# A layer with 16384 gathered experts: eleven launches of a loop body become one unrolled program, and the V rows are gathered by token

## The diff under test

The program is written out for all tiles, with one barrier after the setup and one at the end. Steps s = 0 to 11 take the place of the runs: step s holds the front of tile s, the U rows of tile s-1, the V rows of tile s-2 and the tail of tile s-3. A step has 68 slots, U rows stand in slots 4 to 67, V rows in slots 4 to 63, and the last eight V rows of a tile in slots 0 to 3 of the next step. Semaphores count on through the program, so no buffer needs to be copied for the next run; the rows after the mixer go out to memory (`h1`) and come back two steps later. There are ten buffers in the ring.

V is gathered by token: a gather takes one token's 128 picks, one to each partition, with numbers from a column of the transposed table `idxT`. The sum over picks then runs along the partitions, which is what a matmul sums over. The weights (transposed, `wT`) are spread by DVE into `vst`, for four tokens at a time: 128x32 matrices that are zero but for one column. TensorE multiplies such a matrix with the token's rows; the token's sum lands in one row of a group of 32 rows of `YB`, the other 31 rows get zero added. Tokens that follow each other belong to different groups of 32, and the matmuls of two tokens alternate. All V rows go this way; the additions on DVE and the diagonal matrices on ACT are gone.

The dots read the tokens' vectors from PSUM (`XN`, two banks, written by ACT at the start of a step). Since PSUM has eight banks, the attention scores and outputs now pass through one bank each (`BB`). The mask products and the products of line 519 move from POOL to DVE, so that POOL issues gathers and nothing else. Attention covers exactly the blocks of keys that exist, where before loops padded to four or eight blocks.

```diff
-RING = 8
-AHEAD = 3
-DIAGS = 4
-PER_SLOT = 2
+RING = 10
+QUAD = 32
+VST = 4
+SLOTS = 68
+HEAD = 4
+OVER = 2 * HEAD
...
-def on_tensor(k):
...
+def token(t, n):
+    q = quads_of(t)
+    return QUAD * (n % q) + n // q
...
+def v_tokens(t, s):
+    n = rows_of(t)
+    if t == LAST:
+        return (HEAD, 0, n) if s == t + 2 else (0, n, n)
+    return (HEAD, 0, n - OVER) if s == t + 2 else (0, n - OVER, n)
...
+    XN = psum("xn", D)
...
# GpSimd
-    for s in range(len(plan)):
-        for name in plan[s]:
-            next_part(name)
-        if peer:
-            for kind, k in sched.order[s]:
...
+    for s in range(STEPS):
+        for own in GATHERS[s]:
+            for e in own:
+                kind, i, k = e
+                n, r = NUMBER[e], NUMBER[e] % RING
...
+                if n >= RING:
+                    pool.wait_ge(consumed[r], n // RING)
+                where = idx[i % 2][:, k:k + 1] if kind == "u" else \
+                    idxT[i % 3][:, token(i, k):token(i, k) + 1]
...
# ScalarE
-                act.activation(diag[0:peer, m % DIAGS, 0:peer], ident[0:peer, 0:peer], ACT.Copy,
-                               scale=wgt[0:peer, k:k + 1]).then_inc(S["diag_ready"], 1)
...
+    def rows(i):
+        act.wait_ge(*till("xn_ready", i))
+        if i >= 1:
+            wait_used(act, "u", i - 1, u_picks(i - 1) - 1)
+        act.activation(XN[:, 0:512], an[:, 0:512], ACT.Copy)
+        act.activation(XN[:, 512:D], an[:, 512:D], ACT.Copy).then_inc(S["xn_loaded"], 1)
...
# TensorE
-                        last = pe.matmul(YB[g][0:peer, :], diag[0:peer, m % DIAGS, 0:peer],
-                                         ring[0:peer, r, 512 * g:512 * g + 512],
...
+    def weighted(i, tokens):
...
+        for g in range(2):
+            for n in tokens:
+                r = NUMBER["v", i, n] % RING
+                j = n % q
+                slot = (at("vst_ready", i, 0) + n // q) % VST
+                last = pe.matmul(YB[g][QUAD * j:QUAD * j + QUAD, :], vst[:, slot, j, :],
+                                 ring[:, r, 512 * g:512 * g + 512],
+                                 start=(n // q == 0), stop=(n // q == n_tok // q - 1))
+                if g == 1:
+                    last.then_inc(consumed[r], 1)
...
# VectorE
-                v.scalar_tensor_tensor(out=h_c[0:peer, :], in0=row, scalar=wgt[0:peer, k:k + 1],
-                                       in1=h_c[0:peer, :], op0=ALU.mult, op1=ALU.add)\
...
+    def stationary(i, m):
...
+        v.tensor_tensor(vst[:, n % VST, 0:q, :], bcast(columns, QUAD),
+                        over(unit[:, QUAD - 1 - m:2 * QUAD - 1 - m], q), ALU.mult)\
+            .then_inc(S["vst_ready"], 1)
...
-                v.tensor_tensor_reduce(out=row, in0=row, in1=xn_c[0:peer, :], scale=1.0, scalar=0.0,
+        v.tensor_tensor_reduce(out=ring[:, r, :], in0=ring[:, r, :], in1=XN[:], scale=1.0, scalar=0.0,
...
-        body(front=(0, P, 0, False), blocks=1, plan=[FIRST_PLAN])
-        body(front=(1, P, 1, False), peer=P, blocks=2)
-        with nc.Fori(2, TILES // 2) as i:
-            body(front=(i, P, i, False), peer=P, tail=(i - 2, P, False), blocks=TILES // 2)
...
```

More of the change, by code:

```diff
@@ new lines, with count, at, plan_front @@
+prefix_loaded past_loaded prompt_stored stored past_k_tr past_kT lf_past_ready x_clear x_twice
+proj_done out_even out_odd dve_step act_step
+const_loaded setup_pe setup_ev setup_pool pool_setup dve_setup setup_loaded
+""".split()
+def count(name, i):
+    n = STAGE_ENDS[name]
+    return n if isinstance(n, int) else n(i)
+def at(name, i, v=None):
+    return sum(count(name, j) for j in range(i)) + (count(name, i) if v is None else v)
+def plan_front():
+    plan = [[] for _ in range(SLOTS)]
+    def put(name, *slots):
+        for s in slots:
+            plan[s].append(name)
+    put("wt", 0, 1, 2)
+    put("idx_turn", 0, 1)
+    put("rows", 0)
+    put("norm_mix", 0, 1, 2)
+    put("fox_past", 1, 2, 3)
+    for j in range(6):
+        put(f"conv_in{j}", 3 + j)
+    put("h2_sum", 3)
+    put("tail_norm", 4, 5, 6)
+    for g in range(3):
+        put(f"conv{g}", 6 + 2 * g, 7 + 2 * g, 8 + 2 * g)
+    put("ba_g", 9)
+    put("fox_v1", 10)
+    put("gates", 11, 12)
+    for j in range(4):
+        put(f"gate{j}", 11 + j)
+    put("gdn", 12, 13, 14, 15, 16)
+    put("proj0", 15, 16)
+    put("proj1", 16, 17)
+    put("fox_v0", 16)
+    put("fox_k0", 17)
+    put("fox_k1", 18)
+    put("tail_fin", 18, 19, 20)
+    put("fox_q0", 19)
+    put("fox_q1", 20)
+    put("fox_keys", 20, 21)
+    put("g", 21)
+    put("silu_g", 22)
+    s = 22
+    put("inv0", s, s + 1)
+    for l in range(1, LEVELS):
+        put(f"inv{l}", s + 2 * l - 1, s + 2 * l, s + 2 * l + 1)
+    put("h1_back", 24)
+    s += 2 * LEVELS
+    for h in range(HB):
+        t = 22 + 2 * h
+        put(f"fox_s{h}", t, t + 1, t + 2)
+        put(f"fox_o{h}", t + 3, t + 4, t + 5)
+    put("state", s, s + 2, s + 3, s + 4, s + 5)
+    put("gdn_norm", s + 6, s + 7)
+    s = 42
+    put("fox_norm", s, s + 1)
+    put("mix_turn", s + 2, s + 3)
+    s = 46
+    for j in range(4):
+        put(f"out{j}", s + (2 * j) // 3, s + (2 * j) // 3 + 1)
+    s = 49
+    put("norm_ffn", s, s + 1, s + 2, s + 3)
+    s = 52
+    for j in range(HP):
+        put(f"wq{j}", s + j)
+        if j % 2:
+            put(f"scores{j // 2}", s + j)
+            put(f"halves{j - 1}", s + j + 1)
+            put(f"halves{j}", s + j + 2)
+            put(f"pairs{j // 2}", s + j + 3)
+    put("load_x", 60)
+    put("pick_gate", *range(62, 68))
+    return plan
@@ L286, in _ @@
                 rows = lambda a, w: a.rearrange("(o d) -> o d", o=1).to_broadcast([P, w])
+                sp.dma_start(x[:], t["x_prompt"][0][0:P, :]).then_inc(S["x_loaded"], 16)
+                for n in range(WRING):
+                    load_piece(sp, n)
                 loads = [
```

2263 lines of the change are left out of this document (1126 added, 1137 removed).

## What the kernel has to compute

```python
def layer(h, p, ...):
    a = rmsnorm(h, norm_mix); z = a @ w_in
    o_a = gdn_mixer(...)          # carries a state from tile to tile
    o_b = fox_mixer(...)          # attends to all keys so far
    h = h + concatenate([o_a, o_b]) @ w_out
    h = h + peer(rmsnorm(h, norm_ffn), peer_wq, peer_keys, peer_u, peer_v)
    gate = sigmoid(rmsnorm(h, norm_ple) @ w_ple_gate)
    return h + (p @ w_ple_proj) * gate

def block(xb):                    # peer(), per 128 tokens
    q = xb @ w_q;  s = einsum('thcd,cnd->thcn', q, keys32)
    ...                           # two top-16 of 128, top-16 of their 256 sums
    e = i1 * N_KEYS + i2          # 8 heads x 16 = 128 experts for each token
    a = einsum('thkd,td->thk', u_tab[e], xb)
    wgt = softmax(cv) * gelu(a)
    return einsum('thk,thkd->td', wgt, v_tab[e])
```

## The kernel as it stood

| what | value |
|---|---|
| median of the runs | 4379.45 us (4377.17 to 4383.8) |
| the profiled execution's own time | 4385.39 us |
| its span, first to last instruction | 4383.6 us |
| PE busy | 2950.1 us (67%) |
| DVE busy | 3325.8 us (76%) |
| POOL busy | 2723.0 us (62%) |
| ACT busy | 854.8 us (19%) |
| DMA moved | 1454.21 MB, a mean of 332 GB/s |
| granted TensorE clock, mean | 0.828 of full |

### Profiler output for the unedited kernel

How to read it: one execution, slowest core, us unless ns; L and a number is a source line. 1 busy time by engine, 2 the same in 40 slices (tenths; PEclk the granted TensorE clock), 3 DMA queues, 4 the chain that set the end, 5 groups by cost and what they waited for, 6 DMA issues and landing times. The chain is left out here.

```text
span 4383.6 us, 39840 instructions
## 1 busy us (share of the span) xinstructions
PE 2950.1 (67%) x12882; PEld 2000.8 (46%) x12882; DVE 3325.8 (76%) x6429; ACT 854.8 (19%) x1663; POOL 2723.0 (62%) x2350
## 2 busy tenths in 40 slices
PE   6736566765777666776588577867578575756456
PEld 5634353543455444554365345545355344534222
DVE  3487878777977888687878887687868795787764
ACT  2112111311122112221122112221122112211111
POOL 1046766587657756676657766676657664686574
PEclk9878787977888788988898798888788787878778
DMA  5269998989899998999898989999898989999896
GB/s 181 92 247 358 338 381 312 406 305 361 335 372 350 342 392 322 379 320 378 303 393 327 357 344 359 360 325 376 316 403 306 366 339 267 375 318 362 276 387 241
DMA packets 388059, 1454.21 MB, mean 332 GB/s; under 512 B 64528, under 2 KB 67536, under 8 KB 353296
## 3 DMA queue, kind: packets, MB, share of 16 engines
q0 software_dynamic: 313344, 1140.99, 70.4%
q1 hardware_dynamic: 73200, 305.92, 18.1%
q10 hardware_dynamic: 1312, 4.72, 0.3%
HBM read 1441.69 MB, written 9.51 MB: 331 GB/s over the span
## 5 line engine op out<-in xcount | busy, mean ns | idle before, releaser
L491 POOL DMA_INDIRECT ring<-peer_u,idx_c x1061 | 1292.9, 1219 | 791.9 <-DVE dots L1432 415.6
L1432 DVE CUSTOM_DVE_ANT_0 ring<-ring,xn_c 128x1024 f32<-128x1024 f32 x1088 | 1333.0, 1241 | 497.3 <-DMA ring<-peer_u,idx_c 447.0
L1039 PE MATMUL bank<-ring,diag 128*128 128x512 f32 x1920 | 1172.6, 748 | 795.5 <-DMA ring<-peer_v,idx_c 709.8
L491 POOL DMA_INDIRECT ring<-peer_v,idx_c x1088 | 1223.2, 1124 | 580.5 <-issue 275.1
L1039 PEld LDWEIGHTS bank<-ring,diag 128*128 128x128 f32 x1920 | 413.0, 233 | 1335.2 <-DMA ring<-peer_v,idx_c 894.0
L1440 DVE SCALAR_TENSOR_TENSOR h_c<-ring,wgt,h_c 128x1024 f32<-128x1024 f32 x608 | 807.2, 1328 | 215.6 <-DMA ring<-peer_v,idx_c 206.5
L803 PEld LDWEIGHTS bank<-aT,wring 128*128 128x128 f32 x4608 | 566.7, 203 | 118.6 <-issue 41.4
L803 PE MATMUL bank<-aT,wring 128*128 128x128 f32 x4608 | 572.8, 287 | 64.8 <-DVE aT L1077 27.0
L807 PE MATMUL bank<-wring,aT 128*128 128x256 f32 (+1 forms) x1440 | 348.6, 400 | 32.5 <-DVEq L1314 15.2
L807 PEld LDWEIGHTS bank<-wring,aT 128*128 128x128 f32 x1440 | 288.6, 203 | 107.8 <-issue 61.8
L759 ACT ACTIVATE diag<-ident,wgt 128x128 f32<-128x128 f32 x480 | 179.1, 393 | 373.0 <-PE bank L1039 287.2
(11 more groups left out here) (264 smaller groups left out, 3097.1 us busy)
## 6 DMA issues: line engine op xcount, KB each, us to landing
wring<-w_pieces SPq DMA_DIRECT2D x252, 1024.0 KB, 8.3
wring<-w_pieces SPq DMA_DIRECT2D x18, 1056.0 KB, 8.5
ring<-peer_v,idx_c POOLq DMA_INDIRECT x1088, 6.4
ring<-peer_u,idx_c POOLq DMA_INDIRECT x1061, 6.8
wring<-w_pieces SPq DMA_DIRECT2D x18, 512.0 KB, 6.9
x<-x_prompt SPq DMA_DIRECT2D x8, 512.0 KB, 4.4
out_y_prompt<-arena ACTq DMA_DIRECT2D x8, 512.0 KB, 8.9
out_k_prompt<-kst SPq DMA_DIRECT2D x8, 256.0 KB, 8.7
```

The lines of the kernel that those rows point to most:

```text
L491: pool.indirect_dma_start(out=ring[0:rows, n % RING, :], out_offset=None, in_=t["peer_" + kind], in_offset=bass.IndirectOffsetOnAxis(ap=id ...
L1039: last = pe.matmul(YB[g][0:peer, :], diag[0:peer, m % DIAGS, 0:peer], ring[0:peer, r, 512 * g:512 * g + 512], start=(m == 0), stop=(m == l ...
L1432: v.tensor_tensor_reduce(out=row, in0=row, in1=xn_c[0:peer, :], scale=1.0, scalar=0.0, op0=ALU.mult, op1=ALU.add, accum_out=dots[0:peer, k ...
```

## Expected

DMA at 412 GB/s was the floor, with POOL's gathers holding the middle below it. Full steps of 412+15+8+5 = 440 us, with the other steps and the end, summed to 4049, stated as 4045 us; range 3830 to 4400.

## Measured

The edit saved 7.4% of the run time.

The changed kernel takes 4060.78 us (median of 4 runs, 4056.03 to 4062.07). The kernel before, run on the same chip, takes 4381.62; the ratio is 0.9264 (95% interval 0.9248 to 0.928). The prediction was 4045, its range 3830 to 4400. The mean DMA rate rose from 332 to 360 GB/s, and the granted clock of TensorE from 0.828 to 0.874.

A forecast was written before the change was run, and what follows sets the result against it.

The forecast's parts named there:

- POOL as the limit of the middle: Attention and inverse slots: gathers fall to 0.94 + 0.30 us, POOL stops limiting; at most 37 us a step.
- The second stretch: The 160 us of attention and inverse in a run of the kernel before, at 316 GB/s.
- its sign: Attention and inverse slots at 390 to 412 GB/s would show that POOL was the limit there.
- The choice of experts: Slots 54 to 67: DVE needs 95 us against 77 of DMA and sets the pace; 15 us a step lost.
- the start: Start of a step: new dots wait for XN, weights and front; 8 us lost, between 0 and 25.
- the prediction's sign: DVE over 95% and DMA under 350 GB/s for some 95 us before each step's end: choice of experts sets the pace.
- Waits in the middle: Waits between engines mid-step, TensorE's V rows standing behind each slot's other matmuls: 5 us, bounds 0 and 35.
- the prediction's own sign of being wrong: Steps 3 to 8 differing from 440 us by more than 25, or step 1 taking a full step's time.
- Pairs beside each other: TensorE's V matmuls of two tokens in different column groups overlap: 110 us a step instead of 220.
- DMA full throughout: Rival: the ring also covers step starts and the choice of experts; 3792 us, chance 0.17.
- The middle as slow as now: Rival: waits between engines, not POOL, hold the attention stretch; a step takes 470 us, 4255 in all; chance 0.19.
- TensorE as the bound: Rival: matmuls of two tokens don't overlap, a step takes 500 us; 4465 us in all, slower; chance 0.14.

The follow-up runs named there:

- longer gathers: The changed kernel with the tokens' vectors that the dots read (XN) in SBUF instead of PSUM: 4099.73 us, ratio 0.9374 to the kernel before.
- the run with additions in SBUF: The changed kernel with XN in SBUF and a two-SBUF-input addition after 75 of a tile's 128 dots: 4264.27 us, ratio 0.9745 to the kernel before.
- the run without both: The changed kernel with the convolution's last rows turned by TensorE, so 512 B packets replace 4 B ones and SP doesn't wait before the weights: 4013.39 us.
- both edits: The changed kernel with U rows eight picks forward, V rows four slots back, and the convolution's last rows turned by TensorE: 3939.71 us, ratio 0.9018.
- the run by fours: The changed kernel with TensorE taking V rows of four tokens every second slot instead of two in every slot: 4567.95 us, ratio 1.0436.

## Afterwards

### Why the prediction was right, and where its steps were not

**The sum.** POOL's timeline has the first gather of the program, the first V row of the sample and the last gather, which answer to the earlier trace rows:

```profile
267.63 1.11 POOL L674 DMA_INDIRECT ring<-peer_u,idx  x1 [256.10 <-DVE gate L1643]
...
3914.97 0.94 POOL L674 DMA_INDIRECT ring<-peer_v,idxT  x1 [0.87 <-PE ybank L1218]
...
4012.28 0.94 POOL L674 DMA_INDIRECT ring<-peer_v,idxT  x1 [0.30 <-issue]
```

| term | predicted | measured |
|---|---|---|
| step 0, to the first gather | 258 | 268 |
| step 1, to the writing of XN | 325 | 311 |
| step 2 | 417 | 413 |
| steps 3 to 8 | 2640 | 2664 |
| step 9 | 265 | 259 |
| step 10 | 99 | 97 |
| from the last gather to the end | 45 | 48 |

No term is off by more than 24 us, and the errors partly cancel. The frame of the sum held: a step is its bytes at 412 GB/s plus what a few places lose. Where those places are was told less well.

**POOL as the limit of the middle: not shown by the runs, and left open.** The prediction said "The second stretch is short because of POOL". The gathers did become short, as it said, and its sign (390 to 412 GB/s in the attention slots) came with 393; but the change took several things away at once, so the sign can't tell POOL from the others. Put back, longer gathers cost 48 us, the additions 188 (68 of it in step 1), two buffers 97. That is in sum about the gain of 322 us, but such prices need not add. In the attention slots these edits leave 378, 388 and 377 GB/s, and gathers and additions together 385: nothing that was put back comes near 316.

That doesn't clear POOL, for none of the runs puts back its load of that stretch. These are its gathers in the kernel before, from 2330 to 2490 us:

```profile
L491 POOL DMA_INDIRECT ring<-peer_u,idx_c x48 | 59.4, 1238 | 18.4 <-issue 12.8 <-DVE dots L1432 5.3
L491 POOL DMA_INDIRECT ring<-peer_v,idx_c x48 | 52.5, 1095 | 23.6 <-issue 13.4 <-PE bank L1039 10.2
```

They took 1238 and 1095 ns, against 1052 and 1040 in the same slots of the run with additions in SBUF. With the 0.30 us between gathers and 7.2 us of mask products, POOL was taken for 145 of the 160 us and waited for buffers in 15. An estimate from these rows: without any wait it could have issued (160 - 7.2)/(1.166 + 0.30) = 104 gathers, 341 GB/s, where 96 were issued. So by its trace POOL was close to being the limit of that stretch, and the waits took the rest. Mask products on POOL, the padded blocks of keys, the diagonal matrices on ACT and the barriers were not put back, nor long gathers and eight buffers together.

**The choice of experts: right about the loss, wrong in its place.** I had 15 us there and 8 at the start, with the DMA under 350 GB/s for 95 us. It was 15.5 us for both, in 50 us. In the first 85 us DVE, busy for 72 of them, still took rows as fast as the DMA brought them; only in the last 30, where the picked numbers are found (19 us by my own sum) beside the last dots, was DVE at over 95%, as the prediction's sign had it for 95 us, and POOL waited for its dots. At the start no dot can begin before XN. That the rows' order made a part of the loss is shown by moving eight dots from the end to the start, and V rows the other way, which won 58 us in all; which of the two moves won how much was not tried.

**Waits in the middle: 5 us, measured 5.5 in step 5.** In step 7, with eight blocks of keys, it is more: 359 GB/s over the 120 us from 2885, with PE busy for 112 of them, which is 15 us:

```profile
2885.00:3005.00 120.00, 111.91 (x592) 60.42 (x588) 82.10 (x176) 27.70 (x51) 74.70 (x79) 0.97 0.96 359
```

**The sample's step: a term that was missing.** All of steps 3 to 8 were put at 440. Steps 7 and 8 took 478 and 452, because of the 4-byte packets and SP's wait behind them, 46 us by the run without both. For step 7 the prediction's own sign of being wrong came true (over 25 us from 440); that the time came within 16 us of 4045 all the same is in part luck, since step 1 and steps 3 to 5 came out shorter than put. The profile of before had the hole at 162 GB/s from 3620 us, and a run that is 527 us long (3619 to 4146 us in its trace) where others take 482.

**Pairs beside each other: right.** It was taken without a row. The Trainium skill, "TensorEngine Tiling (Array Packing)", section "Key Properties", says that different tiles can execute matmuls in parallel, and the records agree: 1.91 us for eight, 3.59 in one group. What a change between 128x32 and 128x128 costs, put at no more than 0.16 us, can be read from the starts in the changed kernel's trace: in step 5 a matmul of the same shape starts 0.16 to 0.17 us before the (modelled) end of the one ahead of it, and one after such a change, in some 60 places where it waits for nothing else, 0.07 us before it. That is 0.1 us a change, an estimate of 13 us a step for two changes a slot; TensorE is at 340 us in step 5, against 318 predicted.

**The rivals.** DMA full throughout (3792) comes nearer with each loss removed: 3940 with both edits. The middle as slow as now was out with 393 GB/s. TensorE as the bound was tried by force, and its price was too high: 4336 us with all V rows in one group, not 4465, and not slower than before. I had a step at 500 us since dependent matmuls would wait; it takes 470, with TensorE at 421 and at a granted clock of 0.97.

### What to carry to other kernels

When a kernel streams from memory at the DMA's limit, count what each place loses against that limit, over every step and not over a typical one: an odd step holds odd transfers. A resource that looks slow (a gather of 1.2 us) is the cause of a loss only if nothing else would hold the same buffers as long; put it back before believing it, and see that it is as slow again in the very stretch that you explain. The number of buffers wants a term of its own in the sum: the time from issue to landing, and the time that the slowest reader holds one.

### What the runs showed of the hardware that I had not expected

- Matmuls of 32 columns in different groups overlap by twos and by fours (sixteen records in 1.92 us at the upper level of the clock in the run by fours, where eight in one group take 3.59), and for pairs the order in the queue made no difference.
- 4-byte packets cost the DMA engines time out of all proportion: three rows of 6 KB each took the rate from 414 to 342 GB/s for 60 us, about 10 us of DMA for 18 KB. Issued in a row, the three took 32.95 us of SP's queue; one at a time between weight loads, 0.43 to 1.05 us each.
- TensorE in one group of columns, busy for 421 of 470 us, was granted 0.97 of full clock in that step; with pairs, busy for 340 of 434, it was 0.89; by fours, busy for 302, 0.79 in a step of 500 us. So a part of what overlap saves is given back at the lower of the two levels: eight records took 3.31 us where 0.57 was granted, after 4.15 us without a matmul, and 1.91 where 1.00 was; sixteen took 3.64 and 1.92.
